# Three reorderings on ScalarE and VectorE: casts against value copies, and the emptying of a score bank against a wait

**Profiler page.** How to read it: one execution, slowest core, us unless ns; L and a number is a source line. 1 busy time by engine, 2 the same in 40 slices (tenths; PEclk the granted TensorE clock), 3 DMA queues, 4 the chain that set the end, 5 groups by cost and what they waited for, 6 DMA issues and landing times.

```text
span 1785.1 us, 41544 instructions
## 1 busy us (share of the span) xinstructions
PE 1727.3 (97%) x14518; PEld 1618.6 (91%) x14518; DVE 899.1 (50%) x1142; ACT 675.9 (38%) x1302; POOL 1158.2 (65%) x990
## 2 busy tenths in 40 slices
PE   8899999999999998999999999999999999998898
PEld 7899999999999997999999888889898888888898
DVE  5842421431332116463878856675747667675600
ACT  6433333333334344444544333423334343334333
POOL 4576666666666574777777666566666656665575
PEclk9999999999999998999999999999999999999999
DMA  7588788788887555565575487868768786765453
GB/s 223 155 267 252 260 266 262 249 258 267 263 258 252 164 157 191 184 229 175 176 232 163 154 253 219 255 202 253 217 200 248 221 255 205 248 211 174 158 176 101
DMA packets 275442, 386.11 MB, mean 216 GB/s; under 512 B 18775, under 2 KB 210668, under 8 KB 274796
## 3 DMA queue, kind: packets, MB, share of 16 engines
q1 hardware_dynamic: 268842, 372.97, 66.3%
q10 hardware_dynamic: 6500, 11.95, 1.9%
HBM read 375.46 MB, written 25.90 MB: 225 GB/s over the span
## 4 chain that ended last, share of the span: by engine, by line
PE 41%; POOL 30%; issue 25%; DMA 1%; POOLq 1%; DVE 1%; ACT 0%; ACTq 0%; SPq 0%; DVEq 0%
PE ps L673 35%; POOL w_lo L607 30%; PE ps L677 6%; DMA wring<-in_w_qz 1%; POOLq L606 1%; POOLq L618 0%; ACT wring L1915 0%; DVE big L1430 0%; DMA big<-in_w_qz 0%; DVE big L1428 0%; POOL w_hi L613 0%; ACT big L1800 0%; ACTq L1853 0%; ACT big L1801 0%; POOLq L607 0%
## 5 line engine op out<-in xcount | busy, mean ns | idle before, releaser
L607 POOL TENSOR_TENSOR w_lo<-wring,w_hi 128x512 fp32r<-128x512 f32 x672 | 920.0, 1375 | 396.0 <-ACT w_hi L1680 330.7
L673 PE MATMUL ps<-hn_hi,w_hi 128*128 128x320 f32 (+1 forms) x2960 | 947.0, 320 | 29.2 <-POOL w_lo L607 10.3
L673 PE MATMUL ps<-hn_hi,w_lo 128*128 128x320 f32 (+1 forms) x2960 | 919.2, 311 | 0.0
L673 PE MATMUL ps<-hn_lo,w_hi 128*128 128x320 f32 (+1 forms) x2960 | 919.0, 310 | 0.0
L673 PEld LDWEIGHTS ps<-hn_hi,w_hi 128*128 128x128 f32 (+1 forms) x2960 | 559.6, 189 | 56.5 <-issue 30.0
L673 PEld LDWEIGHTS ps<-hn_lo,w_hi 128*128 128x128 f32 (+1 forms) x2960 | 560.0, 189 | 1.9 <-issue 0.2
L673 PEld LDWEIGHTS ps<-hn_hi,w_lo 128*128 128x128 f32 (+1 forms) x2960 | 559.1, 189 | 0.4
L1680 ACT CAST w_hi<-wring 128x512 fp32r<-128x512 f32 x480 | 295.1, 619 | 513.5 <-PE ps L673 503.2
L613 POOL TENSOR_SCALAR w_hi<-wring 128x512 fp32r<-128x512 f32 x128 | 87.8, 686 | 133.2 <-PE ps L673 79.5
L318 ACT COPY big<-ps 128x512 f32<-128x512 f32 x160 | 86.8, 589 | 177.3 <-PE ps L677 176.0
L673 PE MATMUL ps<-big 128*32 128x512 f32 (+7 forms) x1216 | 136.7, 371 | 6.2 <-issue 4.5
(11 more groups left out here) (168 smaller groups left out, 1318.7 us busy)
## 6 DMA issues: line engine op xcount, KB each, us to landing
wring<-in_w_in_a SPq DMA_DIRECT2D x128, 512.0 KB, 4.3
big<-in_cache_kv SPq DMA_DIRECT2D x128, 512.0 KB, 5.8
wring<-in_cache_kv SPq DMA_DIRECT2D x192, 256.0 KB, 3.9
wring<-in_w_qz SPq DMA_DIRECT2D x128, 256.0 KB, 4.0
wring<-in_w_kv SPq DMA_DIRECT2D x48, 512.0 KB, 3.6
wring<-in_w_out_a SPq DMA_DIRECT2D x32, 512.0 KB, 3.7
wring<-in_w_qz SPq DMA_DIRECT2D x32, 512.0 KB, 4.1
wring<-in_state_win SPq DMA_DIRECT2D x64, 256.0 KB, 3.8
```

The lines of the kernel that those rows point to most:

```text
L607: nc.gpsimd.tensor_tensor(w_lo[:, h], raw, as_f32(w_hi[:, h]), ALU.subtract).then_inc(split_out, 1)
L673: return nc.tensor.matmul(out, lhsT, rhs, start=start, stop=stop, **kw)
```

**Old kernel.**

| What | Value |
|---|---|
| median of 3 runs | 1789.4 us (1788.84 to 1790.6) |
| the profiled execution | 1786.89 us, span 1785.1 us |
| TensorE products, weight loads | 1727.3 us (97%), 1618.6 us (91%) |
| GpSimd, VectorE, ScalarE busy | 1158.2, 899.1, 675.9 us |
| mean granted TensorE clock | 0.989 |
| granted clock at 601.0 to 602.0, 602.0 to 605.4, 605.4 to 612.0 us | 1.00, 0.50, 1.00 |
| longest waits in total: ScalarE's casts for TensorE's products | 503.2 us, 398 times |
| GpSimd's remainders for ScalarE's casts | 330.7 us, 371 times |

**Computes.**

```python
def short_conv_layer(x, prev, g, w_in, w_conv, w_out):
    u = rms_norm(x, g) @ w_in                       # 2048 x 8192
    b_gate, c_gate, h, z = jnp.split(u, 4, axis=-1)
    cp = jnp.concatenate([prev, c_gate * h], axis=1)
    ...
    return x + (jax.nn.silu(z) * (b_gate * conv)) @ w_out, cp[:, T:]

kv = rms_norm(x, g_kv) @ w_kv                       # 2048 x 3072, keys and values, three branches
kvc = compress(past and new rows, w_cmp)            # one key and value per block of 64

q, zg = nsa_query(x, pos, g, w_qz, g_q)             # queries, gates of the three branches
s = q k_cmp * scale;  p = masked_softmax(s);  o_cmp = p v_cmp
score = p summed over the heads of a group, then the 16 best blocks
o_sel = softmax(q k_selected) v_selected
o_win = softmax(q k_window) v_window
x = x + ((o_cmp, o_sel, o_win) * zg).sum() @ w_out
```

**Change tried.** ScalarE casts three granules instead of none ahead of `values_out(B - 1)`, up to granule 31, and at the ends of the first two passes of the key and value projection it casts three of the next pass's four first granules ahead of the copy of the last value unit. VectorE runs `win_bank` of the step before ahead of its wait for the compressed exponential, instead of behind the normalising that follows it. No operation is added or removed.

```diff
                 negmax(0, msb).then_inc(cexp_in, 1)
+                if later:
+                    win_bank(i - 1)
                 dve.wait_ge(cexp_out, i + 1)
                 normalise(0, pcm).then_inc(p_ready, 1)
                 if later:
-                    win_bank(i - 1)
                     gate_denominator(i - 1, 2)
...
                 if i == 0:
-                    lead_w(i, at, 20, 28)
+                    lead_w(i, at, 20, 31)
                     values_out(B - 1)
-                    lead_w(i, at, 28, 32 + HS)
+                    lead_w(i, at, 31, 32 + HS)
...
                     for q in range(4):
                         lead_b(q)
                         lead_w(i, at, 32 + q, 33 + q)
+                else:
+                    lead_w(i, at, 32, 31 + HS)
                 act.wait_ge(w_used, (i * 8 + (1 + U_KV + 8)) * HALF)
                 act.wait_ge(hs_full, i * 2 + 2)
                 s.copy(sq, ps[:, 2:4, 0:NT]).then_inc(vr_out, 1)
                 if i < 2:
-                    lead_w(i, at, 32, 32 + HS)
+                    lead_w(i, at, 31 + HS, 32 + HS)
```

**Predicted.** TensorE, busy 97% of the span, was taken to set the pace, so only its pauses could be saved: 2.2 + 0.7 + 4.1 + 4.5 = 11.5 us, from 1789.4 to 1777.9 us, range 1775.0 to 1782.0 us.

**Outcome.** Faster: a run takes 0.75% less time than it did.

| | before | after |
|---|---|---|
| median | 1789.8 us (1788.84 to 1790.6, 4 runs) | 1778.74 us (1777.25 to 1779.79, 4 runs) |
| ratio | | 0.9925, 95% interval 0.9907 to 0.9943 |
| profiled execution, span | 1786.89 us, 1785.1 us | 1778.4 us, 1776.6 us |
| TensorE products, weight loads | 1727.3, 1618.6 us | 1725.7, 1616.5 us |
| mean granted TensorE clock | 0.989 | 0.99 |

The kernel is faster by 11.1 us in the medians, and the prediction was 1777.9 us. The ratio of 0.9925 isn't the quotient of the two medians (0.9938); it would be 13.4 us, with 10.2 to 16.6 us as its interval, and the 11.1 us lie inside. Between the two profiled executions 8.5 us went: TensorE's idle time fell from 57.8 to 50.9 us, and its busy time by 1.6 us.

A forecast was written before the change was run, and what follows sets the result against it.

The forecast's parts named there:

- Pauses at the borders: First output projection and both key and value projection borders: casting three granules ahead of ScalarE's copy saves 2.2 and 4.1 us.
- The half clock behind a pause: First output projection border: about twelve products at 0.47 instead of 0.31 us, some 1.4 us; cause left open, 0.7 counted.
- The score bank: Main loop, seven steps: emptying bank 6 in VectorE's wait for the exponential removes TensorE's waits, 4.5 us.
- That VectorE's chain would be as much earlier as the bank: Main loop: with the bank copy put ahead, VectorE's chain after it is earlier by the same 0.68 us.
- The feared case: Pauses only cover GpSimd and weight transfers; TensorE meets the splits later, 1790 us; within 0.2% 0.05, slower 0.02.

**Why the prediction was right.**

The main cause is the one foreseen: TensorE, which sets the time, stood at ten places for work that another engine could do earlier, and no longer does. It stood 2.25 us in the first output projection and twice 2.04 us in the key and value projection, because ScalarE copied a result before it cast the next weights, and 0.55 us or more in each of seven steps of the main loop, because VectorE emptied a score bank only behind a wait and a normalising. With the three borders alone the kernel took 1781.22 us against 1790.98 us, ratio 0.994 (0.9927 to 0.9952); with the score bank alone 1786.57 us against 1792.73 us, ratio 0.997 (0.9958 to 0.9983); with both, 1778.74 us against 1789.8 us. In the trace after the change TensorE is busy in all of the 30, 20 and 20 us around the borders, where it lacked 2.25, 2.18 and 2.04 us before.

Point by point:

- Pauses at the borders, 2.2 and 4.1 us: right. They are the latency of the first granule. With one granule cast ahead of the copy instead of three, the pauses were 0.32, 0.26 and 0.26 us, since a granule gives TensorE 1.75 us of work.
- The half clock behind a pause, put at 0.7 us for one border: right in kind, too small. In the traces of kernels that kept a pause of 2.0 to 2.3 us at a border, the granted clock fell to 0.50 behind 6 of 12 such pauses (3 of 4 in the output projection, 3 of 8 in the key and value projection), between at once and 1.3 us after TensorE went on. The 30 products behind such a pause then took 6.0 us instead of 4.5 us, so it cost 1.5 us each time. At the 12 borders without a pause, or with one of 0.3 us, it never fell. So half of 1.5 us belongs to each of three borders on average, 2.3 us in place of 0.7 us, and pauses and clock make 8.6 us. The prediction counted none for the two later borders; their pauses had no half clock behind them in the one trace it was made from.
- Borders alone measured 10.8 us (8.6 to 13.1). Part of it goes with a granted clock that was higher over the whole execution: 0.9907 in the mean of its six runs, 0.9868 in the eleven runs before. Half of three borders, with 3.4 us at half the clock each, explain 0.0014 of that 0.0039. Among the runs of one kernel (101 runs, of the kernel before and of six others with a part of the change or a variant of it) 0.001 of granted clock goes with about 1.0 us; by this estimate 3.9 us of the gain in the means, 10.5 us, go with the clock, and 6.6 us are left, beside 6.3 us of pauses. Whether the borders raised the rest of the clock, or chance did, stays open.
- The score bank, 4.5 us: the gain alone was 5.4 us (3.0 to 7.5). The 4.5 us were read from one trace, and that was a low one: in the four other traces with the bank emptied at its old place the seven pauses made 5.1, 5.3, 6.3 and 6.7 us. Two things were left out. The group of eight score matmuls lasted 1.26 us behind a pause and 1.06 us without one, 1.4 us in seven steps. And in two of the seven steps TensorE now waits 0.4 and 0.7 us for VectorE's next result, a copy behind the 4.15 us reciprocal. They nearly cancel: an undisturbed step went from 77.96 to 77.15 us, and the seven together from 548.3 to 543.8 us.
- The sum: 11.5 us foreseen, 11.1 us measured in the medians. That they lie so close is partly luck. The clock term was 1.6 us too small and the pauses of the bank were read from a low trace, while new waits of 1.1 us in the main loop and one of 0.98 us behind the output projection were not in the sum. The parts alone add up to 16.2 us (10.8 and 5.4), more than the 11.1 us of the whole, or 13.4 us (10.2 to 16.6) by its ratio. The intervals overlap, and the four runs of the whole had a mean clock of 0.989, as the profiled run of the kernel before had, so no loss from putting the parts together is shown.
- That VectorE's chain would be as much earlier as the bank was said in passing, and it was needed: with the bank emptied behind the wait but ahead of the normalising, TensorE's pause fell from 0.55 to 0.34 us while VectorE's chain stayed, the steps did not get shorter (77.96 us in both where nothing disturbs them), and the ratio was 0.9993 (0.9979 to 1.0007). The chain had 0.32 us of slack.
- The feared case, that TensorE would run into GpSimd's subtractions a little later, did not come: with the borders alone no new pause stands near them. GpSimd needs 1.30 us for a granule there and TensorE 1.75 us. The pause of 0.98 us for a subtraction at 710.79 us, some 110 us behind the first border, is no sign of it: with the score bank alone, where the borders were as before, TensorE stood 1.84 us at that granule.

The Trainium skill, page "TensorE: Matmul & The Clock Gate", section "What's actually happening", states two clock levels, 1.2 and 2.4 GHz, chosen by how busy TensorE has been; the granted 0.50 and 1.00 here agree.

**What to carry to other kernels.**

At a border between two phases, look at what the pacing engine's feeder does first: a copy that waits for the old phase's last result should stand behind at least one piece of work for the new phase that is already free to run. One piece took most of the pause here (2.0 to 2.3 us became 0.3 us), as it lasts nearly as long as the copy and the next piece take. Put the release of a buffer into a wait that the releasing engine has anyway, and check that the rest of its chain moves forward too, since a consumer freed at one place goes no further than that engine's next result. Count the slow clock that a pause can bring with it as part of the pause. Read a pause from more than one trace before you price it, and compare the granted clock of the runs before you give a gain to the change.

**What the runs showed of the hardware that was not expected.**

- A pause of 2.0 to 2.3 us in otherwise unbroken TensorE work was followed by the half clock in 6 of 12 cases, under the same instructions: in one execution the products behind a pause of 2.25 us started 0.26 us apart, in another, behind the same pause, 0.15 us.
- The granted clock averaged over an execution was 0.984 to 0.991 in 33 runs of one kernel on one chip, and the time went with it: a median of 1795.0 us in the ten runs at 0.986 or less, 1790.9 us in the eleven at 0.989 or more.
- VectorE's scaling of 128 x 128 values (the normalising) took 0.29 us alone and 1.30 us when it started 0.05 us after a subtraction of GpSimd that lasted 1.27 us; it ended 0.08 us behind it. In seven steps of one trace it took 0.29 to 1.30 us, and TensorE's pause for the bank behind it ranged from 0.55 to 1.54 us with it, 0.24 to 0.26 us longer than the scaling in each step. The Trainium skill, page "SBUF — State Buffer", section "Who interferes with whom", says that such an operation can need a port pair which VectorE shares with GpSimd, and that the one that comes second waits until the first is through; these times agree.
